# Two of the four weight sums of each seven-product set computed by GpSimd

## The diff under test

GpSimd makes t1 and t3 of each set, in the down product and in the gates; VectorE makes t2 and t4 from them. Two new semaphores count GpSimd's sums: `w_sums_pool` (one for both sums of a pair of the down product) and `w_sums7_pool` (one for each sum of the gates). The waits that guarded the two sums on VectorE go to GpSimd with them. In the gates TensorE and VectorE wait for t1 and t3 on the new semaphore.

```diff
-W_SUMS7, X_SUMS7 = ["t1", "t3", "t2", "t4"], ["s1", "s3", "s2", "s4"]
+W_SUMS7, W_SUMS7_POOL, X_SUMS7 = ["t2", "t4"], ["t1", "t3"], ["s1", "s3", "s2", "s4"]
...
+            tt = nc.gpsimd.tensor_tensor
+            pool.wait_ge(down_loaded, 48)
+            for i in range(NPAIR):
+                for n, first in (("downA", 5), ("downB", 7), ("downC", 9)):
+                    if i == first:
+                        pool.wait_ge(dense_loaded[RING_SLOT[UNIT[n]]], dense_loads(UNIT[n]))
+                if i == 1:
+                    pool.wait_ge(ff_filled, 2 * NPAIR)
+                if i >= 2:
+                    pool.wait_ge(w_sums_used, i - 1)
+                b = down_at(i)
+                tt(w_sum(i, 0), b[:, 0, 512:1024], b[:, 0, 0:512], ALU.subtract)
+                tt(w_sum(i, 2), b[:, 1, 512:1024], b[:, 0, 512:1024], ALU.subtract).then_inc(w_sums_pool, 1)
+            for g in range(4):
+                b11, b12, b21, b22 = columns7(g)
+                for n in "01":
+                    u = UNIT[SEVENS[g] + n]
+                    pool.wait_ge(dense_loaded[RING_SLOT[u]], dense_loads(u))
+                if g:
+                    pool.wait_ge(seven_filled, count7(g - 1, ORDER7, 6))
+                    pool.wait_ge(w_sums7_ready, count7(g - 1, W_SUMS7, "t4"))
+                tt(w_sum_a, b12, b11, ALU.subtract).then_inc(w_sums7_pool, 1)
+                if g:
+                    pool.wait_ge(seven_filled, count7(g - 1, ORDER7, 7))
+                tt(w_sum_b, b22, b12, ALU.subtract).then_inc(w_sums7_pool, 1)
...
-                    if w_sum:
+                    if w_sum in W_SUMS7:
                         pe.wait_ge(w_sums7_ready, count7(g, W_SUMS7, w_sum))
+                    if w_sum in W_SUMS7_POOL:
+                        pe.wait_ge(w_sums7_pool, count7(g, W_SUMS7_POOL, w_sum))
...
-                if i == 1:
-                    dve.wait_ge(ff_filled, 2 * NPAIR)
-                if i >= 2:
-                    dve.wait_ge(w_sums_used, i - 1)
                 b = down_at(i)
-                b11, b12, b21, b22 = b[:, 0, 0:512], b[:, 0, 512:1024], b[:, 1, 0:512], b[:, 1, 512:1024]
-                t1, t2, t3 = (w_sum(i, j) for j in range(3))
-                v.tensor_tensor(t1, b12, b11, ALU.subtract)
-                then(v.tensor_tensor(t3, b22, b12, ALU.subtract))
+                b12, b21, b22 = b[:, 0, 512:1024], b[:, 1, 0:512], b[:, 1, 512:1024]
+                t1, t2 = w_sum(i, 0), w_sum(i, 1)
+                dve.wait_ge(w_sums_pool, i + 1)
                 then(v.tensor_tensor(t2, b22, t1, ALU.subtract))
                 v.tensor_tensor(b12, b21, t2, ALU.subtract).then_inc(w_sums, 1)
...
-                dve.wait_ge(w_sums7_ready, count7(g, W_SUMS7, "t3"))
+                dve.wait_ge(w_sums7_pool, count7(g, W_SUMS7_POOL, "t3"))
                 v.tensor_tensor(w_sum_a, b22, w_sum_a, ALU.subtract).then_inc(w_sums7_ready, 1)
...
                 sum7(g, r2_, r1_, 6, "u2")
-                if next_x is not None:
-                    first_w_sums(g + 1, (1,))
                 sum7(g, r3_, r2_, 7, "u3")
                 results(g, 1, 1)
-                if next_x is not None:
-                    first_w_sums(g + 1, (3,))
...
                     if (a, q) == ("cx1", 3):
-                        first_w_sums(0)
                         first_x_sums(0, hT)
```

More of the change, by code:

```diff
@@ L450, in two_blocks @@
         x_sums, w_sums, w_sums_used = sem("x_sums"), sem("w_sums"), sem("w_sums_used")
+        w_sums_pool, w_sums7_pool = sem("w_sums_pool"), sem("w_sums7_pool")
         cc_ready, conv_in, conv_mid, cbz_ready = (sem(n) for n in ("cc_ready", "conv_in", "conv_mid", "cbz_ready"))
@@ L522, in dense_loads, with columns7 @@
             return 16 * n
+        def columns7(g):
+            w0, w1 = (dense_at(RING_SLOT[UNIT[SEVENS[g] + n]]).rearrange("p (c n) -> p c n", c=KC) for n in "01")
+            return w0[:, 0:4, :], w1[:, 0:4, :], w0[:, 4:8, :], w1[:, 4:8, :]
         @block.sync
@@ L1928, in rows7 @@
                 return x[:, 0:4, 0:P], x[:, 4:8, 0:P], x[:, 0:4, P:S], x[:, 4:8, P:S]
[L1930 to L1948, removed]
             def first_x_sums(g, x):
```

## The computation

```python
# block 1, FFN
h = h + (jax.nn.silu(gate) * up) @ w_down            # (256 x 2816) @ (2816 x 1024)
# block 2, mixer: u, y (conv and attention outputs) are 256 x 1024, each weight 1024 x 1024
merged = jax.nn.sigmoid(u @ w_gc) * (cbz @ w_conv_out) + jax.nn.sigmoid(u @ w_ga) * (o @ w_attn_out)
h = h + merged @ w_o
# then 64 experts, 2 of them per token: (silu(x @ w1[e]) * (x @ w3[e])) @ w2[e]
```

## Where the time went without the edit

| | before |
|---|---|
| time, median of 3 runs | 1600.43 us |
| profiled execution: its own time | 1606.55 us |
| profiled execution: its span | 1604.7 us |
| TensorE matmul busy (share of the span) | 1296.9 us (81%) |
| VectorE busy | 431.8 us (27%) |
| ScalarE busy | 218.7 us (14%) |
| GpSimd busy, instructions | 13.9 us (1%), 26 |
| chain that ended last, by engine | PE 60%, DMA 35%, DVE 3%, ACT 1% |
| mean granted TensorE clock, share of full speed | 0.911 |

### Profiler output for the unedited kernel

How to read it: one execution, slowest core, us unless ns; L and a number is a source line. 1 busy time by engine, 2 the same in 40 slices (tenths; PEclk the granted TensorE clock), 3 DMA queues, 4 the chain that set the end, 5 groups by cost and what they waited for, 6 DMA issues and landing times.

```text
span 1604.7 us, 15980 instructions
## 1 busy us (share of the span) xinstructions
PE 1296.9 (81%) x6657; PEld 722.4 (45%) x6657; DVE 431.8 (27%) x1017; ACT 218.7 (14%) x523; POOL 13.9 (1%) x26
## 2 busy tenths in 40 slices
PE   7999999999999999998657757657567577577576
PEld 4665688864488744554323323323223223223231
DVE  3344233384154566331110110110111111111111
ACT  3334323211022100210000000000000000000000
POOL 2000000000000000000000000000000000000000
PEclk9999999999999999999888888879879888888888
DMA  9441087412632457889999999999999999999996
GB/s 294 161 153 53 11 288 261 157 52 85 230 124 87 156 180 273 352 345 427 427 428 428 428 428 428 426 429 427 427 428 428 427 429 426 428 427 427 428 425 266
DMA packets 91393, 501.79 MB, mean 313 GB/s; under 512 B 6669, under 2 KB 34689, under 8 KB 65216
## 3 DMA queue, kind: packets, MB, share of 16 engines
q1 hardware_dynamic: 90560, 500.00, 76.8%
q0 software_dynamic: 768, 0.85, 0.4%
HBM read 499.78 MB, written 1.05 MB: 312 GB/s over the span
## 4 chain that ended last, share of the span: by engine, by line
PE 60%; DMA 35%; DVE 3%; ACT 1%; issue 1%; SPq 0%; ACTq 0%; DVEq 0%
DMA arena<-in_w 35%; PE ps L1317 9%; PE ps L1019 9%; PE ps L699 7%; PE ps L1193 6%; PE ps L694 5%; PE ps L1337 4%; PE ps L1300 4%; PE ps L1050 3%; PE ps L1346 2%; PE ps L874 2%; PE ps L1245 2%; DVE moe_turned L2191 1%; PE ps L1328 1%; PE ps L1090 1%
## 5 line engine op out<-in xcount | busy, mean ns | idle before, releaser
L1317 PE MATMUL ps<-arena,hT 128*32 128x512 f32 x2048 | 288.9, 727 | 255.4 <-DMA arena<-in_w 250.9
L1317 PEld LDWEIGHTS ps<-arena,hT 128*32 128x32 f32 x2048 | 80.6, 130 | 462.7 <-issue 462.7
L1019 PE MATMUL ps<-hT,arena 128*128 128x256 f32 x704 | 154.1, 382 | 1.0 <-ACT hT L2252 1.0
L2189 DVE TENSOR_TENSOR moe_hid<-moe_hid,ps 64x512 f32<-64x512 f32 x32 | 22.1, 689 | 484.4 <-ACT moe_hid L2536 484.4
L1337 PE MATMUL ps<-arena,moe_turned 128*32 128x512 f32 x1024 | 124.4, 629 | 25.1 <-DVE moe_turned L2191 25.1
L1019 PEld LDWEIGHTS ps<-hT,arena 128*128 128x128 f32 x704 | 135.1, 192 | 20.1 <-DVE hT L1467 1.3
L699 PE MATMUL ps<-hT,arena 128*128 128x256 f32 x512 | 113.9, 380 | 0.1
L2536 ACT ACTIVATE moe_hid<-ps 64x512 f32<-64x512 f32 x32 | 18.9, 589 | 679.6 <-PE ps L1317 679.6
L699 PEld LDWEIGHTS ps<-hT,arena 128*128 128x128 f32 x512 | 96.8, 190 | 15.0 <-issue 2.2
L694 PE MATMUL ps<-arena,hT 128*128 128x512 f32 x192 | 84.1, 594 | 0.0
L1193 PE MATMUL ps<-arena 128*128 128x512 f32 x176 | 77.0, 592 | 0.0
(11 more groups left out here) (397 smaller groups left out, 1074.3 us busy)
## 6 DMA issues: line engine op xcount, KB each, us to landing
arena<-in_w SPq DMA_DIRECT2D x192, 2048.0 KB, 37.8
arena<-in_w_in SPq DMA_DIRECT2D x18, 2048.0 KB, 8.3
arena<-in_w_up SPq DMA_DIRECT2D x22, 1024.0 KB, 6.8
arena<-in_w_down SPq DMA_DIRECT2D x5, 2048.0 KB, 12.2
arena<-in_w_out SPq DMA_DIRECT2D x2, 2048.0 KB, 14.3
arena<-in_w_conv_out SPq DMA_DIRECT2D x2, 2048.0 KB, 8.5
arena<-in_w_attn_out SPq DMA_DIRECT2D x2, 2048.0 KB, 8.4
arena<-in_w_o SPq DMA_DIRECT2D x2, 2048.0 KB, 8.1
```

Source lines behind the costliest of these rows:

```text
L1019: last = mm(ps[:, 2 * s + a, g * S:(g + 1) * S], up[:, c, g, a * P:(a + 1) * P], hT[:, c, :], start=(c == 0), stop=(c == KC - 1))
L1317: last = mm(ps[k * CAP:(k + 1) * CAP, UP, :], x[:, c, (k % 2) * CAP:(k % 2 + 1) * CAP], w[:, at:at + DE], start=(c == 0), stop=(c == KC - 1))
```

## A guess before measuring

TensorE was taken to bound the kernel where the change acts. Midway between free and 3 us lost, less 0.6 us of idle won back (3.0 / 2 - 0.6), about +1 us, rounded up to 1601.8 us for launches; range 1599.2 to 1606.5.

## Measured

New time over old: 1.0049, so close to no change.

The changed kernel took 1611.65 us (median of 7 runs, 1608.47 to 1613.60) against 1602.90 us for the kernel before, measured again beside it (7 runs, 1600.11 to 1606.80). The ratio is 1.0049, with a 95% interval of 1.0034 to 1.0064: slower, by some 7.9 us (0.0049 x 1602.9; the interval is 5.4 to 10.3 us, and the two medians lie 8.75 us apart).

What follows compares the result with a forecast made beforehand.

Steps and rivals of the forecast that it cites:

- TensorE bounds the stage: Where the change acts: TensorE bounds the kernel; in the gates its matmuls form one unbroken piece of the chain of waits.
- time lost early reaches the end whole: After the gates the chain alternates between TensorE and expert-weight DMA, so a microsecond lost earlier should reach the end whole.
- the gates would not move: Gates: at twice VectorE's 2.29 us both GpSimd sums end by about 570, before their product starts near 573.6.
- VectorE's chain had 0.9 us to spare a round: Down product: VectorE's four sums end at 358.62, TensorE loads the next weights at 359.55, so 0.9 us is spare.
- a round grows by some 0.65 us at twice VectorE's time: Down product: at 1.38 us a GpSimd sum, each round grows some 0.65, over four and a half rounds 3 us.
- the prediction's own sum: Down product round: VectorE gives back two sums (1.3 us); GpSimd adds two and a semaphore of about 0.1.
- the way to a worse end: Down product: engines hinder each other, a sum takes 2 us, rounds grow by 1.9, about 1608 us; slower overall 0.27.
- VectorE's lighter load would win 0.6 us at the start of the stage: Start of the down product: VectorE's lighter load gives back perhaps 0.6 us of idle.

## Looking back

### Why the prediction was wrong

The prediction was 1601.8 us, within 1599.2 to 1606.5, 1.4 us above a measured 1600.43. The change measured 0.49% slower (7.9 us; 1611.65 against 1602.90 us). The main cause: sums on VectorE and on GpSimd that read both inputs from SBUF do not run side by side. A VectorE sum of 128x512 stretched from 0.69 to as much as 1.75 us, a GpSimd one from 1.26 to 1.76, and TensorE, which waits for both, took 66.5 us for the down product in place of 58.0. With VectorE's two sums given one input from PSUM, so that they read SBUF once, they took 0.69 us again and 6.3 of the 8.5 us came back.

- That TensorE bounds the stage, and that time lost early reaches the end whole: right. The down product grew by 2.2 us with one input of VectorE's sums from PSUM, by 4.7 with a third buffer, by 8.5 with the change, and by 19.0 with two GpSimd sums a pair that nobody read beside all four on VectorE. The times grew by 2.4, 4.5, 7.9 and 16 us, each agreeing with the stage's growth within its interval.
- That the gates would not move: right. Their products took 93.56 us before and after, and GpSimd's sums were done about 4 us before they were needed. With GpSimd at the gates' sums alone the kernel was not slower (ratio 0.9983, 0.9966 to 0.9999).
- That VectorE's chain had 0.9 us to spare a round, so that GpSimd's two sums are free up to 1.05 us each and a round grows by some 0.65 us at twice VectorE's time: right in size. A GpSimd sum that met no other took 1.26 us, 1.8 times 0.69. The Trainium skill's 1.96 ("GPSIMD Engine Reference", section 3.1) is stated for 2048 elements; there the traces show 4.52 against 2.29 us, 1.97 times. With 1.26 us the prediction's own sum gives 2 x (1.26 - 1.05) = 0.42 us a round, 1.9 us over four and a half rounds. With one input of VectorE's sums from PSUM, the four rounds from the third pair's product 5 on ran without stalls and took 1.6 us more than before (27.98 against 26.38 us). Most of it, 1.2 us, fell on the last of them, though, and the full rounds before it grew by no more than 0.2.
- The step that failed: the sum took VectorE's remaining two sums at their old 0.69 us and GpSimd's as one duration, as if the engines ran independently. That they hinder each other stood in the prediction only as the way to a worse end, with a price (about 1608 us) from a slower GpSimd alone. That this price, 7.6 us above the kernel before, lies near the measured 7.9 is luck: it took 2 us for a GpSimd sum, and they averaged 1.33 to 1.44 us in this stage. Sums that overlapped stalled, on either engine, also the small sums of activations that VectorE makes early in the stage (0.29 became 1.24 us).
- That VectorE's lighter load would win 0.6 us at the start of the stage: wrong, by the same step. Up to the third pair's product 5 the stage lost 2.6 us (12.47 us in place of 9.89), and TensorE idled 2.86 us there in place of 0.29.
- The prediction had no term for the clock. Behind that wait the granted clock was 0.57 on average from 344 to 348 us, towards the lower of its levels (1.2 of 2.4 GHz), where it was 1.00 before, and the next round took 8.67 us in place of 6.98. Up to the last pair the loss is 6.0 us of idle time and 2.5 us of longer matmul time, of which this round is 1.7.

With one input from PSUM the down product still took 2.2 us more than before. By that kernel's rows about 0.6 us of them are stalls of the sums of activations at the start, and 1.6 us the longer way through two engines. What stays open is what each stall costs by itself: no kernel kept the clock up with the stalls in place, and each stage was measured in one profiled execution.

### What to carry to other kernels

Before an elementwise operation with two SBUF inputs is moved from VectorE to GpSimd, look at what VectorE does at the same time: if that too reads two SBUF inputs, the work is not shared but queued, and GpSimd's longer operation (1.26 against 0.69 us) is what VectorE waits behind. An input that comes from PSUM avoids it: such sums on VectorE kept 0.68 and 0.69 us beside a running GpSimd sum. The move is harmless where the consumer has microseconds to spare, as in the gates, and harmful where TensorE waits for the sums within one round.

### What the runs showed of the hardware

A stalled operation shows as a long duration, not as idle time: VectorE's ended about 0.55 us after GpSimd's, nearly its whole own 0.69, and GpSimd's gained 0.45 us. Two GpSimd sums in a row do not keep VectorE out for both: it gets in between them, one operation at a time. Behind TensorE's idle time of 2.86 us the matmuls ran at a granted clock of 0.57 (344 to 348 us), and the round there took 8.67 us in place of 6.98: that wait cost 1.7 us beyond its own length. Behind the later idle times of 1.11, 1.15 and 1.52 us of the same kernel the clock stayed at 1.00.
